# Gate projections moved behind z, their gated products kept in fp32 in three ring slots, and the retention outputs written straight into the mix

## The chip, the cores and the metric

One Trainium2 chip; the kernel runs on all eight of its cores, each with its own tokens and the same weights. The metric is the device time of one execution in microseconds, set by the slowest core. Engines: PE multiplies matrices, ACT evaluates functions from tables, DVE works element by element, POOL issues the weight loads here (and six tiny powers), SP issues the other transfers.

## What is computed

Two layers, each a mixer and a squared-ReLU MLP with modulated norms. The change lies in the mixer of layer 0, which is, cut to what matters:

```python
proj = h @ w_in
q, k, v, g, u, z = split(proj)                 # 512, 512, 1024, 1024, 512, 512 columns
o, s_fin = bidir_retention(q, k, v, ...)       # 4 heads of 256 value columns
o = o * rsqrt(mean(o * o, -1) + EPS)           # per head
ret_out = silu(g) * o
gm_out = gelu(u) * (gmlp_ws @ norm(gelu(z)) + gmlp_b)
out = concat([ret_out, gm_out]) @ w_out
```

## The kernel before

Each core holds 768 token columns (three blocks of 256). Activations lie transposed, channels on partitions, so a projection unit of 128 output channels is eight matmuls of 512 columns and eight of 256 (the two column groups GRPS). Weights stream through a ring of eight slots of 8 KB per partition. POOL issues one load after another in the order of `stream`; load i waits until load i-3 has landed (INFLIGHT) and until the piece that held its slot before (`free_order`) has been used. Slot 7 is lent at the start to a normed copy of other tokens.

Every engine runs a list written out by hand, and waits on the counters of the other engines. On PE the part around the change is: q, k, u; the k and v of other tokens; six `z_group`s with the first two `spatial`s; then a loop of twelve steps i, each with `v_group(i)`, `final_state(i-3)`, `out_T(i-5)` (the retention output j=i-5, a head and a block, in PSUM bank 3, 5 or 6), `scores(i)` and `out_stats(i-6)` (column sums of its squares, in bank 7); then the eight `g_unit`s (128 gate channels each), between which the remaining states, outputs, stats and four `modulation` units lie; then the output projection `out0` in eight column groups `mg` of twelve contraction tiles, then the MLP.

For one retention output j: ACT squares it (`o_square`, L1116), PE sums (`out_stats`), ACT takes Ln (L1125) and Exp (L1127) (`o_rms`), DVE multiplies the output by that into `onorm` in bf16 (`o_out`, L1484), which frees the bank for output j+3. For one gate unit m: ACT takes tanh(g/2) from PSUM into `gtmp` (`g_out`, L1147), DVE makes (tanh+1)*g (`gate`, L1507), which frees the gate banks, and then multiplies by `onorm` into `mixT` (L1512). The two are interleaved: `g_out(0..5)` has an `o_rms` between its two column groups, `gate(0..5)` an `o_out`. `out0` 0 and 1 start with eleven of the twelve tiles after `mixT` 6, and take the last after `mixT` 7.

Ahead of that, DVE works through `z_stats` and `z_shift` (L1417 to L1425) for six token tiles of z, copies `Sin_now` (L1466), and adds and multiplies `gm_out` (L1433, L1435); POOL raises to a power between (L361); ACT normalizes (`z_norm`, L1086).

Of the kernel before, what the change touches and what calls it, by code (L numbers as in the profile page):

```python
# [11 lines left out]
NT = 768  # L12
# [59 lines left out]
MODS_GATE = {3: (0, 4, 0), 4: (0, 4, 1), 5: (0, 2, 0), 6: (0, 2, 1)}  # L72
# [12 lines left out]
def weight_stream():  # L85

    s = [("mod", 0, 1, 0), ("mod", 0, 0, 0), ("in0", 0, IN0["q"]), ("mod", 0, 1, 1), ("mod", 0, 0, 1)]
    s += [("in0", 0, IN0[p]) for p in ("k", "u", "v0", "v1", "z", "g0", "g1")]
    s += [("mod",) + MODS_GATE[m] for m in sorted(MODS_GATE)]
    for b in range(4):  # L90
        s.append(("out0", 0, b))
        if b in (0, 1):
            s.append(("mod",) + MODS_OUT0[2 * b + 1])
    for l in (0, 1):
        if l == 1:
            placed = 0
            for m in range(8):
                while placed < (3 * m + 2) // 4 + 1:
                    s.append(("in1", 1, placed))
                    placed += 1  # L100
                if m in MODS_IN1:
# [12 lines left out]
    free += [("in0", 0, IN0["g0"])] + s[12:16] + [("in0", 0, IN0["g1"])] + s[16:]  # L114
    for key in BEHIND:
        free.remove(key)
        free.insert(free.index(BEHIND[key]) + 1, key)
    return s, free


def _build(nc, counts):
# [40 lines left out]
    hT = sb("hT", [128, 8, HW], BF16)  # L162
    ring = [sb(f"ring{i}", [128, 4096], BF16) for i in range(NSLOT)]
    ident = sb("ident", [128, 128])
# [35 lines left out]
    pos["at"] = at_tq  # L200
    gtmp = sb("gtmp", [128, 2, NT])
# [81 lines left out]
    where = {"lent": NSLOT - 1}  # L283
# [53 lines left out]
    def pool_program(pool):  # L337
        def load(i):
            if i == 0:
                for k in (0, 2, 4):  # L340
                    pool.wait_ge(*ld[f"x{k}"].at(0))
            if i >= INFLIGHT:
                pool.wait_ge(*piece_ready(stream[i - INFLIGHT]))
            if i >= NSLOT - 1:
                old = free_order[i - NSLOT + 1]
                pool.wait_ge(*(ve if old[0] == "mod" and old[1:3] in MOD_ROWS else mm).at("piece", old))
# [15 lines left out]
        for i in range(15, NP):  # L362
            load(i)


    def pe_program(pe):
# [187 lines left out]
        mm.mark("piece", "lent")  # L554
# [25 lines left out]
        def out_T(j):  # L580
# [22 lines left out]
            readers[b] = [ve.at("onorm", j)]  # L603
# [51 lines left out]
        v_group(0)  # L655
        claim(7)
        for i in range(12):
            if i > 0:
                v_group(i)
            if i < 4:  # L660
                spatial(2 + i)
            if i >= 3:
                final_state(i - 3)
            if i >= 5:
                out_T(i - 5)
            scores(i)
            if i >= 6:
                out_stats(i - 6)
        mm.mark("piece", ("in0", 0, IN0["v0"]))
        mm.mark("piece", ("in0", 0, IN0["v1"]))  # L670


        def g_unit(m, between=None):
# [4 lines left out]
            for gi in (1, 0):  # L678
# [6 lines left out]
                if between is not None and gi == 1:  # L685
                    out_stats(between)
            if m % 4 == 3:
                mm.mark("piece", ("in0", 0, IN0[p]))
            if m in MODS_GATE:
                modulation(*MODS_GATE[m], gbank[("mod",) + MODS_GATE[m]][0])  # L690

        final_state(9)
        out_T(7)
        g_unit(0, between=6)
        final_state(10)
        final_state(11)
        out_T(8)
        g_unit(1, between=7)
        out_T(9)
        g_unit(2, between=8)  # L700
        out_T(10)
        g_unit(3, between=9)
        out_T(11)
        g_unit(4, between=10)
        g_unit(5, between=11)
        readers[7] = [ac.at("rln", 11)]
        for m in range(6, 8):
            g_unit(m)
        phase_end("gate", mm)


# [57 lines left out]
        order = [8, 9, 10, 11, 0, 1, 2, 3, 4, 5, 6, 7]  # L769
        pe.wait_ge(*piece_ready(("out0", 0, 0)))  # L770
# [152 lines left out]
    def act_program(act):  # L923
# [195 lines left out]
        def o_rms(j):  # L1119
# [3 lines left out]
            if j >= 3:  # L1123
                act.wait_ge(*ve.at("onorm", j - 3))
# [14 lines left out]


        def g_out(m, between=None):
            if m >= 2:
                act.wait_ge(*ve.at("mix", m - 2))
            for gi in (1, 0):
                a, b_, c = GRPS[gi]
                act.wait_ge(*mm.at("g", m, gi))
                act.activation(gtmp[:, m % 2, a:b_], PS[gbank[("g", m)][gi]][:, 0:b_ - a], AF.Tanh, scale=0.5).then_inc(*ac.up("tanh", m, gi))  # L1147
                if between is not None and gi == 1:
                    o_rms(between)

        o_square(7)
        g_out(0, between=6)
        state_out(10)
        state_out(11)
        o_square(8)
        g_out(1, between=7)
        o_square(9)
        g_out(2, between=8)
        o_square(10)
        g_out(3, between=9)  # L1160
        o_square(11)
        g_out(4, between=10)
        g_out(5, between=11)
        for m in range(6, 8):
            g_out(m)
# [89 lines left out]
    def dve_program(dve):  # L1255
# [207 lines left out]
        gm_out(0)  # L1463
# [16 lines left out]
        def o_out(j):  # L1480
            h, blk = pair(j)
            ro = rstd[:, j % 3 * 256:(j % 3 + 1) * 256]
            dve.wait_ge(*ac.at("ror", j))
            dve.tensor_tensor(onorm[:, 2 * h:2 * h + 2, blk * 256:(blk + 1) * 256], PS[(3, 5, 6)[j % 3]][:, :].rearrange("p (e n) -> p e n", e=2),  # L1484
                              ro.unsqueeze(1).broadcast_to([128, 2, 256]), OP.mult).then_inc(*ve.up("onorm", j))

        for i in range(12):
# [3 lines left out]
            if i < 4:  # L1491
                gm_out(1 + i)
# [3 lines left out]
            if i == 4:  # L1496
                gm_out(5)
# [3 lines left out]


        def gate(m, between=None):
            for gi in (1, 0):
                a, b_, c = GRPS[gi]
                dve.wait_ge(*ac.at("tanh", m, gi))
                dve.scalar_tensor_tensor(gtmp[:, m % 2, a:b_], gtmp[:, m % 2, a:b_], 1.0, PS[gbank[("g", m)][gi]][:, 0:b_ - a], OP.add, OP.mult  # L1507
                                         ).then_inc(*ve.up("gate", m, gi))
                if between is not None and gi == 1:
                    o_out(between)  # L1510
            dve.wait_ge(*ve.at("gate", m, 0))
            dve.tensor_tensor(mixT[:, m, :], gtmp[:, m % 2, :], onorm[:, m, :], OP.mult).then_inc(*ve.up("mix", m))  # L1512

        for m in range(8):
            gate(m, between=m + 6 if m < 6 else None)
            if m in MODS_GATE:
                modulation(*MODS_GATE[m], gbank[("mod",) + MODS_GATE[m]][0])
# [182 lines left out]
    for m, banks in enumerate(((1, 4), (0, 2), (1, 4), (0, 2), (1, 4), (0, 2), (6, 5), (1, 4))):  # L1700
        gbank[("g", m)] = banks
    for m, b in zip(sorted(MODS_GATE), (3, 3, 3, 7)):
        gbank[("mod",) + MODS_GATE[m]] = (b,)
# [132 lines left out]
```

## Time and profile before

| | us |
|---|---|
| median of 3 runs (674.04 to 675.09) | 674.46 |
| the profiled execution | 669.9 |
| its span on the slowest core, core 5 | 668.9 |
| PE busy in it | 625.7 (94%) |
| DVE busy | 369.6 (55%) |
| ACT busy | 328.3 (49%) |

The span is cut into 40 equal slices of 16.7 us where a row has 40 digits; a digit is a tenth of the slice. PEclk is the clock that was granted to PE, as a share of full speed. In a timeline a line gives start, duration, engine, line of the code, operation, operands and count, and in brackets the idle time of the engine before it with what ended that idle time; the lines of one engine overlap a little, since an instruction's latency is shown and not its pitch.

### The profile page before, as it was taken

The numbers are of one execution on the slowest core, as the hardware profiler recorded it, in microseconds if no ns is written. First come the engines' busy times: TensorE is split into PE (matmuls) and PEld (weight loads), VectorE is DVE, ScalarE is ACT, GpSimd is POOL, SyncE is SP. The second block draws the span as 40 slices with busy tenths as digits, with TensorE's granted clock in tenths as the row PEclk, the third lists the DMA queues.
The fourth block names the chain that finished last, engine by engine and source line by source line (L and its number), as shares of the span: only waits on it lengthen the run. The fifth ranks groups of instructions, "written<-read, shape, count | busy, mean of one in ns | idle before, by whom it ended". The sixth has DMA issues, their size and how long they took to land.

```text
span 668.9 us, 12281 instructions; the slowest of 8 cores (664.7 to 668.9 us)
## 1 busy us (share of the span) xinstructions
PE 625.7 (94%) x4207; PEld 373.8 (56%) x4207; DVE 369.6 (55%) x782; ACT 328.3 (49%) x575; POOL 45.2 (7%) x87
## 2 busy tenths in 40 slices
PE   0699999998789999999999999999999999999994
PEld 0255654565456656556665655666565656544584
DVE  0274543955554556666997114988857676312134
ACT  0746654568854478777121214333568777410011
POOL 1000001200010000000100000000000000000000
PEclk9988999999799999999999999999999999999998
DMA  8999998726699996696899999899984577650013
GB/s 232 155 168 207 225 181 144 152 88 121 139 155 173 172 166 112 106 163 110 128 166 173 169 175 171 148 158 171 170 141 84 107 122 131 104 86 1 0 56 135
DMA packets 18877, 93.04 MB, mean 139 GB/s; under 512 B 2432, under 2 KB 6912, under 8 KB 9216
## 3 DMA queue, kind: packets, MB, share of 16 engines
q0 software_dynamic: 11088, 78.78, 70.6%
q1 hardware_dynamic: 7728, 13.47, 6.3%
q8 instruction: 35, 0.57, 0.3%
q14 instruction: 26, 0.21, 0.1%
HBM read 164.73 MB, written 6.29 MB: 256 GB/s over the span
## 4 chain that ended last, share of the span: by engine, by line
PE 83%; DMA 7%; issue 3%; DVE 3%; ACT 3%; DVEq 0%; SPq 0%; POOL 0%; ACTq 0%; POOLq 0%
PE ps L718 53%; PE ps L377 15%; PE ps L900 12%; DMA ring<-l_w_mod 5%; DMA xT<-xin 2%; PE ps L457 1%; ACT L1125 1%; DVE bst L1417 1%; ACT gtmp L1147 1%; DVE xT L1654 0%; PE ps L395 0%; PE ps L453 0%; PE ps L575 0%; PE ps L475 0%; ACT sqo L1018 0%
## 5 line engine op out<-in xcount | busy, mean ns | idle before, releaser
L718 PE MATMUL ps<-hT,ring 128*128 128x512 bf16 (+1 forms) x1408 | 231.7, 326 | 0.5 <-DVE wbias L1585 0.3
L718 PEld LDWEIGHTS ps<-hT,ring 128*128 128x128 bf16 x1408 | 137.4, 98 | 90.5 <-issue 1.0
L1587 DVE TENSOR_TENSOR tq<-ps,rstd 128x256 f32<-128x256 f32 (+1 forms) x160 | 87.0, 555 | 60.8 <-ACT aT L1195 37.5
L1192 ACT ACTIVATE rl<-tq,wbias 128x256 f32<-128x256 f32 (+1 forms) x128 | 76.3, 606 | 27.3 <-DVE tq L1587 26.1
L718 PE MATMUL ps<-aT,ring 128*128 128x512 bf16 (+1 forms) x512 | 84.2, 326 | 0.0
L900 PE MATMUL ps<-aT,ring 128*128 128x512 bf16 (+1 forms) x512 | 83.9, 326 | 0.0
L1287 DVE SCALAR_TENSOR_TENSOR prod<-ring,scB 128x1024 bf16<-128x1024 bf16 x64 | 76.0, 1217 | 0.0
L1180 ACT ACTIVATE hT<-xT,Amod 128x256 bf16<-128x256 f32 (+1 forms) x48 | 26.8, 606 | 89.4 <-DVE xT L1551 89.4
L900 PEld LDWEIGHTS ps<-aT,ring 128*128 128x128 bf16 x512 | 50.1, 98 | 33.5
L718 PEld LDWEIGHTS ps<-aT,ring 128*128 128x128 bf16 x512 | 49.9, 98 | 32.3
L1551 DVE SCALAR_TENSOR_TENSOR xT<-ps,mod,xT 128x256 f32<-128x256 f32 (+1 forms) x48 | 28.6, 614 | 53.8 <-PE ps L718 53.8
L1195 ACT ACTIVATE aT<-rl 128x768 bf16<-128x768 f32 x64 | 54.0, 843 | 5.9
L377 PE MATMUL ps<-hT,ring 128*128 128x256 bf16 (+1 forms) x256 | 46.3, 333 | 2.8 <-ACT Sfp L1107 2.8
L1663 DVE SCALAR_TENSOR_TENSOR xT<-ps,mod,xT 128x512 f32<-128x512 f32 (+1 forms) x16 | 9.9, 617 | 62.3 <-PE ps L900 60.2
L377 PEld LDWEIGHTS ps<-hT,ring 128*128 128x128 bf16 x256 | 25.3, 100 | 17.8 <-issue 4.1
L377 PE MATMUL ps<-ring,hT 128*128 128x512 bf16 x144 | 33.5, 379 | 0.0
L350 POOL DMA_DIRECT2D ring<-l_ffn_w x32 | 16.9, 528 | 229.6 <-PE ps L718 147.0
L1245 ACT ACTIVATE tq<-xT 128x512 f32<-128x512 f32 (+1 forms) x12 | 6.3, 522 | 51.2 <-DVE xT L1663 41.6
L394 PE MATMUL ps<-nsq,ones_bf 128*128 128x256 bf16 x22 | 6.8, 308 | 19.0 <-ACT nsq L936 19.0
L718 PE MATMUL ps<-mixT,ring 128*128 128x256 bf16 (+1 forms) x128 | 23.4, 326 | 0.0
L936 ACT ACTIVATE nsq<-xT 128x768 bf16<-128x768 f32 x20 | 16.3, 831 | 14.0 <-DVE xT L1551 13.1
L377 PE MATMUL ps<-scT,ring 128*128 128x2 bf16 x512 | 15.1, 163 | 8.3 <-DVE onorm L1484 4.0
(150 smaller groups left out, 657.9 us busy)
## 6 DMA issues: line engine op xcount, KB each, us to landing
ring<-l_ffn_w POOLq DMA_DIRECT2D x32, 1024.0 KB, 13.4
ring<-l_w_mod POOLq DMA_DIRECT2D x24, 1024.0 KB, 16.7
ring<-l_w_in POOLq DMA_DIRECT2D x14, 1024.0 KB, 19.1
xT<-xin SPq DMA_DIRECT2D x4, 768.0 KB, 9.7
ns<-Sfp SPq DMA_DIRECT2D x12, 256.0 KB, 3.2
ring<-l_w_out POOLq DMA_DIRECT2D x4, 768.0 KB, 9.4
xo<-xoth SPq DMA_DIRECT2D x2, 1024.0 KB, 19.1
ring<-l_w_out POOLq DMA_DIRECT2D x2, 1024.0 KB, 15.6
```

Of the source, the lines that this page charges most:

```text
L350: pool.dma_start(out=ring[where[stream[i]]][:, 0:n], in_=src).then_inc(*slot[where[stream[i]]].up(i, by=16))
L377: inst = pe.matmul(out, l, r, start=(i == 0), stop=(i == n - 1))
L718: inst = pe.matmul(PS[b][:, 0:width], w[:, k, m * 128:(m + 1) * 128], rhs(k), start=(first and k == ks[0]), stop=(last and k == ks[-1]))
L900: inst = pe.matmul(PS[b][:, 0:b_ - a], w[:, k, :], aT[:, k, a:b_], start=(k == 0), stop=(k == 31))
L936: act.activation(nsq[:, k % 2, :], xT[:, k, :], AF.Square).then_inc(*ac.up("nsq", n, k))
L1180: act.activation(hT[:, mg, a:b_], xT[:, mg, a:b_], AF.Copy, scale=Amod[:, l * 2 + ni, mg, c:c + 1]).then_inc(*ac.up("h", n, mg, gi))
L1192: act.activation(rl[:, m % 2, a:b_], tq[m % 3][:, a:b_], AF.Relu, bias=wbias[2 * l][:, m, c:c + 1]).then_inc(*ac.up("relu", l, m, gi))
L1195: act.activation(aT[:, m, :], rl[:, m % 2, :], AF.Square).then_inc(*ac.up("a", l, m))
L1287: dve.scalar_tensor_tensor(prod[:, c, :], w[:, j, :], 1.0, scB[:, c, :], OP.mult, OP.mult, accum_out=macc[:, r, j, c:c + 1]).then_inc(*ve. ...
L1551: dve.scalar_tensor_tensor(xT[:, mg, a:b_], PS[pbank[key + (mg,)] + gi][:, 0:b_ - a], mod[l][:, which * 8 + mg, c:c + 1], xT[:, mg, a:b_], ...
L1587: dve.tensor_tensor(out[:, a:b_], PS[b][:, 0:b_ - a], rstd[:, a:b_], OP.mult).then_inc(*ve.up(*sig, gi))
L1663: dve.scalar_tensor_tensor(xT[:, mg, a:b_], PS[(8 * gi + mg) % 6][:, 0:b_ - a], mod[1][:, 40 + mg, c:c + 1], xT[:, mg, a:b_], OP.mult, OP. ...
```

## The change

The eight gate units move from behind the loop to right behind z, on PE, ACT and DVE. Their tanh goes to a new fp32 tile `sg` of 24 KB per partition, which lies over ring slots 5, 6 and 7; `gate` makes (tanh+1)*g in place there. `o_out` now first multiplies the block of `sg` by the output's 1/rms in place and then multiplies the PSUM output by that, straight into `mixT`; `onorm`, `gtmp` and the product of the two are gone. Slots 5 to 7 come back to the ring after `o_out(5)` and after `o_out(11)` (LENT). The four modulations go into the loop (after steps 1 and 3) and behind it. `spatial(2..5)` and `gm_out` go between the gate units. The first two column groups of `out0` start with eight tiles (the gMLP's four and heads 0 and 1) between the last outputs. On POOL three loads move behind the six powers, and the loads' order of slots is new. Cut to that (all of the four modulations' bank numbers and the new helper `LENT` included):

```diff
+MODS_MIX = ((0, 4, 0), (0, 4, 1), (0, 2, 0), (0, 2, 1))
+LENT = ("lent5", "lent6", "lent7")
-    free = [s[0], s[1], s[3], s[4]] + [("in0", 0, IN0[p]) for p in ("q", "u", "k")] + ["lent"]
-    free += [("in0", 0, IN0[p]) for p in ("z", "v0", "v1")]
-    free += [("in0", 0, IN0["g0"])] + s[12:16] + [("in0", 0, IN0["g1"])] + s[16:]
+    free = [s[0], s[1], s[3], s[4]] + [("in0", 0, IN0[p]) for p in ("q", "z", "g0", "g1")] + s[12:14]
+    free += [("in0", 0, IN0["v0"]), ("in0", 0, IN0["v1"]), "lent5"] + s[14:16] + ["lent6", "lent7"] + s[16:]
...
+    pos["at"] = at_ring + 5 * 8192
+    sg = sb("sg", [128, 8, NT])
-    gtmp = sb("gtmp", [128, 2, NT])
...
-        for i in range(15):
+        for i in range(12):
             load(i)
...
-        for i in range(15, NP):
+        for i in range(12, NP):
             load(i)
...
-            readers[b] = [ve.at("onorm", j)]
+            readers[b] = [ve.at("mix", j)]
...
+        for m in range(8):
             g_unit(m)
-        phase_end("gate", mm)
+            if m < 4:
+                spatial(2 + m)
...
+        v_group(0)
+        claim(7)
+        for i in range(12):
+            if i > 0:
+                v_group(i)
+            if i == 5:
+                mm.mark("piece", ("in0", 0, IN0["v0"]))
+            if i >= 3:
+                final_state(i - 3)
+            if i >= 5:
+                out_T(i - 5)
+            scores(i)
+            if i >= 6:
+                out_stats(i - 6)
+            if i in (1, 3):
+                mod_mix(i // 2, 3)
+        mm.mark("piece", ("in0", 0, IN0["v1"]))
...
+        def early(mg, gi):
+            chunk(("out0", mg), gi, w, mg, (mA, mB)[gi], (512, 256)[gi], order[:8], True, False)
+
+        final_state(9)
+        out_T(7)
+        mod_mix(2, 4)
+        out_stats(6)
+        final_state(10)
+        out_T(8)
+        mod_mix(3, 1)
+        out_stats(7)
+        final_state(11)
+        out_T(9)
         pe.wait_ge(*piece_ready(("out0", 0, 0)))
-        w = piece(("out0", 0, 0))
         pe.wait_ge(*ve.at("gm", 5))
-        pe.wait_ge(*ve.at("mix", 6))
-        for mg in range(2):
-            chunk(("out0", mg), 1, w, mg, mB, 256, order[:11], True, False)
-            chunk(("out0", mg), 0, w, mg, mA, 512, order[:11], True, False)
-        pe.wait_ge(*ve.at("mix", 7))
-        for mg in range(2):
-            chunk(("out0", mg), 1, w, mg, mB, 256, order[11:], False, True)
-            chunk(("out0", mg), 0, w, mg, mA, 512, order[11:], False, True)
+        pe.wait_ge(*ve.at("mix", 5))
+        early(0, 1)
+        out_stats(8)
+        out_T(10)
+        early(0, 0)
+        out_stats(9)
+        out_T(11)
+        early(1, 0)
+        out_stats(10)
+        early(1, 1)
+        out_stats(11)
+        pe.wait_ge(*ve.at("mix", 9))
+        for gi in (0, 1):
+            if gi == 1:
+                pe.wait_ge(*ve.at("mix", 11))
+            for mg in range(2):
+                chunk(("out0", mg), gi, w, mg, (mA, mB)[gi], (512, 256)[gi], order[8:], False, True)
...
+        def g_out(m):
+            for gi in (1, 0):
+                a, b_, c = GRPS[gi]
+                act.wait_ge(*mm.at("g", m, gi))
+                act.activation(sg[:, m, a:b_], PS[gbank[("g", m)][gi]][:, 0:b_ - a], AF.Tanh, scale=0.5).then_inc(*ac.up("tanh", m, gi))
+
+        for m in range(8):
+            g_out(m)
...
+            gate_ = sg[:, 2 * h:2 * h + 2, blk * 256:(blk + 1) * 256]
             dve.wait_ge(*ac.at("ror", j))
-            dve.tensor_tensor(onorm[:, 2 * h:2 * h + 2, blk * 256:(blk + 1) * 256], PS[(3, 5, 6)[j % 3]][:, :].rearrange("p (e n) -> p e n", e=2),
-                              ro.unsqueeze(1).broadcast_to([128, 2, 256]), OP.mult).then_inc(*ve.up("onorm", j))
+            dve.tensor_tensor(gate_, gate_, rstd[:, j % 3 * 256:(j % 3 + 1) * 256].unsqueeze(1).broadcast_to([128, 2, 256]), OP.mult
+                              ).then_inc(*ve.up("weighed", j))
+            dve.wait_ge(*ve.at("weighed", j))
+            dve.tensor_tensor(mixT[:, 2 * h:2 * h + 2, blk * 256:(blk + 1) * 256], PS[(3, 5, 6)[j % 3]][:, :].rearrange("p (e n) -> p e n", e=2),
+                              gate_, OP.mult).then_inc(*ve.up("mix", j))
+            if j == 5:
+                ve.mark("piece", "lent5")
+        def gate(m):
+            for gi in (1, 0):
+                a, b_, c = GRPS[gi]
+                dve.wait_ge(*ac.at("tanh", m, gi))
+                dve.scalar_tensor_tensor(sg[:, m, a:b_], sg[:, m, a:b_], 1.0, PS[gbank[("g", m)][gi]][:, 0:b_ - a], OP.add, OP.mult
+                                         ).then_inc(*ve.up("gate", m, gi))
+        gm_out(0)
+        gm_out(1)
+        for m in range(8):
+            gate(m)
+            if m < 4:
+                gm_out(2 + m)
...
+        modulation(*MODS_MIX[2], 4)
+        o_out(6)
+        modulation(*MODS_MIX[3], 1)
+        for j in range(7, 12):
+            o_out(j)
+        ve.mark("piece", "lent6")
+        ve.mark("piece", "lent7")
...
-    for m, banks in enumerate(((1, 4), (0, 2), (1, 4), (0, 2), (1, 4), (0, 2), (6, 5), (1, 4))):
-        gbank[("g", m)] = banks
+    for m in range(8):
+        gbank[("g", m)] = ((0, 1), (2, 4))[m % 2]
```

On ACT the list behind the loop becomes `o_square` and `o_rms` in turn with `state_out(10)` and `state_out(11)` between, without gate work.

## Rows read from the trace of the kernel before

**Rows 1.** The page: granted PE clock in tenths, in 40 slices of the span.

```profile
PEclk9988999999799999999999999999999999999998
```

**Rows 2.** Timeline of PE, from z's end to the output projection.

```profile
120.21 1.89 PE L377 MATMUL ps<-ring,hT 128*128 128x512 bf16 x8
...
126.64 0.38 PE L640 MATMUL ps<-wsT,zn 128*128 128x128 bf16 x4 [0.21 <-ACT v_tok L1099]
...
155.34 0.38 PE L377 MATMUL ps<-sqR,ones_bf 128*128 128x256 bf16 x2
...
164.41 1.03 PE L377 MATMUL ps<-hT,ring 128*128 128x256 bf16 x8 [2.81 <-ACT Sfp L1107]
...
172.75 0.38 PE L377 MATMUL ps<-sqR,ones_bf 128*128 128x256 bf16 x2 [0.36 <-ACT rstd L1125]
172.96 1.89 PE L377 MATMUL ps<-hT,ring 128*128 128x512 bf16 x8
178.82 0.99 PE L377 MATMUL ps<-scT,ring 128*128 128x2 bf16 x32 [3.97 <-DVE onorm L1484]
...
189.21 0.94 PE L377 MATMUL ps<-scT,ring 128*128 128x2 bf16 x32 [0.50 <-DVE mod L1267]
...
197.80 0.60 PE L718 MATMUL ps<-gmT,ring 128*128 128x256 bf16 x4 [1.63 <-DVE gtmp L1507]
...
205.60 0.94 PE L377 MATMUL ps<-scT,ring 128*128 128x2 bf16 x32
```

**Rows 3.** Busy time by stretch (PE, PEld, DVE, ACT, POOL, then granted PE clock, DMA).

```profile
126.00:157.00 31.00, 30.69 (x213) 20.17 (x211) 21.38 (x37) 19.55 (x39) 0.72 (x2) 1.00 0.40 110
...
178.80:182.20 3.40, 3.38 (x45) 2.65 (x46) 2.02 (x6) 1.58 (x3) 0.53 (x1) 0.50 0.99 201
182.20:185.00 2.80, 2.80 (x14) 1.30 (x13) 0.42 (x1) 2.32 (x4) 0.00 (x0) 0.72 0.96 149
```

**Rows 4.** Chain of waits around PE's longest idle time: start, us, what.

```profile
175.70 1.28 ACT L1125
...
176.99 0.39 ACT rstd L1125
...
177.47 0.42 ACT rstd L1127
...
177.99 0.70 DVE onorm L1484
```

**Rows 5.** Groups by line and shape, 90 to 200 us: busy, mean ns, idle before.

```profile
L1125 ACT ACT_TABLE_LOAD x7 | 9.0, 1283 | 0.2
L1147 ACT ACT_TABLE_LOAD x7 | 9.0, 1283 | 0.3 <-PE ps L377 0.2
...
L1484 DVE TENSOR_TENSOR onorm<-ps,rstd 128x512 bf16<-128x512 f32 x12 | 8.3, 692 | 10.8 <-ACT rstd L1127 10.8
...
L1512 DVE TENSOR_TENSOR mixT<-gtmp,onorm 128x768 bf16<-128x768 f32 x8 | 7.7, 958 | 1.2 <-DVE gtmp L1507 0.5
...
L1507 DVE SCALAR_TENSOR_TENSOR gtmp<-gtmp,ps 128x256 f32<-128x256 f32 x8 | 3.3, 416 | 2.7 <-ACT gtmp L1147 2.6
```

**Rows 6.** Timeline of DVE behind z.

```profile
121.87 0.68 DVE L1417 BATCH_NORM_STATS2 bst<-zg 128x6 f32<-128x512 f32 x1
...
124.79 0.16 DVE L1425 SCALAR_TENSOR_TENSOR bst<-bst 128x1 f32<-128x1 f32 x1 [0.44 <-POOL bst L361]
124.89 0.70 DVE L1433 TENSOR_TENSOR ps<-ps,gbB 128x512 f32<-128x512 f32 x1
...
126.30 0.68 DVE L1477 TENSOR_TENSOR PT<-ps,Mm 128x512 bf16<-128x512 f32 x1
```

**Rows 7.** Timeline of POOL: weight loads issued, and what each waited for.

```profile
206.31 0.53 POOL L350 DMA_DIRECT2D ring<-l_ffn_w x1 [9.06 <-PE ps L718]
...
220.32 0.53 POOL L350 DMA_DIRECT2D ring<-l_w_mod x1 [4.89 <-DMA ring<-l_ffn_w]
```

**Rows 8.** All weight loads together: time from issue to landing.

```profile
DMA to landing us min/median/max: 7.6/16.4/26.5
```

More of the change, by code:

```diff
@@ L71 @@
 IN0 = {"q": 0, "k": 1, "v0": 2, "v1": 3, "g0": 4, "g1": 5, "u": 6, "z": 7}
-MODS_GATE = {3: (0, 4, 0), 4: (0, 4, 1), 5: (0, 2, 0), 6: (0, 2, 1)}
+MODS_MIX = ((0, 4, 0), (0, 4, 1), (0, 2, 0), (0, 2, 1))
+LENT = ("lent5", "lent6", "lent7")
 MODS_OUT0 = {1: (0, 3, 0), 3: (0, 3, 1)}
@@ L88, in weight_stream @@
     s += [("in0", 0, IN0[p]) for p in ("k", "u", "v0", "v1", "z", "g0", "g1")]
-    s += [("mod",) + MODS_GATE[m] for m in sorted(MODS_GATE)]
+    s += [("mod",) + m for m in MODS_MIX]
     for b in range(4):
@@ L162, in _build @@
     hT = sb("hT", [128, 8, HW], BF16)
+    at_ring = pos["at"]
     ring = [sb(f"ring{i}", [128, 4096], BF16) for i in range(NSLOT)]
+    after_ring = pos["at"]
+    pos["at"] = at_ring + 5 * 8192
+    sg = sb("sg", [128, 8, NT])
+    assert pos["at"] == after_ring
     ident = sb("ident", [128, 128])
@@ L198, in _build @@
     Sfp2 = sb("Sfp2", [128, 2, 256])
-    pos["at"] = at_tq
-    gtmp = sb("gtmp", [128, 2, NT])
     pos["at"] = at_tq
@@ L282, in _build @@
     NP = len(stream)
-    where = {"lent": NSLOT - 1}
+    where = {name: 5 + i for i, name in enumerate(LENT)}
     fill = {}
@@ L345, in load @@
                 old = free_order[i - NSLOT + 1]
-                pool.wait_ge(*(ve if old[0] == "mod" and old[1:3] in MOD_ROWS else mm).at("piece", old))
+                pool.wait_ge(*(ve if old in LENT or old[0] == "mod" and old[1:3] in MOD_ROWS else mm).at("piece", old))
             kind, l, *rest = stream[i]
@@ L553, in pe_program @@
         mm.mark("piece", ("in0", 0, IN0["k"]))
-        mm.mark("piece", "lent")
         def v_group(i):
@@ L652, in pe_program, with g_unit @@
         mm.mark("piece", ("in0", 0, IN0["z"]))
[L655 to L673, printed above, removed]
+        def g_unit(m):
             p = f"g{m // 4}"
@@ L684, in g_unit, with mod_mix @@
                 readers[b] = [ve.at("gate", m, gi)]
-                if between is not None and gi == 1:
-                    out_stats(between)
             if m % 4 == 3:
                 mm.mark("piece", ("in0", 0, IN0[p]))
[L689 to L707, printed above, removed]
-            g_unit(m)
-        phase_end("gate", mm)
+        for m in range(8):
+            g_unit(m)
+            if m < 4:
+                spatial(2 + m)
+        def mod_mix(i, b):
+            modulation(*MODS_MIX[i], b)
+        v_group(0)
[15 more added lines that the diff above has]
+        mm.mark("piece", ("in0", 0, IN0["v1"]))
         def chunk(key, gi, w, m, rhs, width, ks, first, last):
@@ L769, in pe_program @@
         order = [8, 9, 10, 11, 0, 1, 2, 3, 4, 5, 6, 7]
+        w = piece(("out0", 0, 0))
+        def early(mg, gi):
[10 more added lines that the diff above has]
+        out_T(9)
         pe.wait_ge(*piece_ready(("out0", 0, 0)))
-        w = piece(("out0", 0, 0))
         pe.wait_ge(*ve.at("gm", 5))
-        pe.wait_ge(*ve.at("mix", 6))
-        for mg in range(2):
-            chunk(("out0", mg), 1, w, mg, mB, 256, order[:11], True, False)
-            chunk(("out0", mg), 0, w, mg, mA, 512, order[:11], True, False)
-        pe.wait_ge(*ve.at("mix", 7))
-        for mg in range(2):
-            chunk(("out0", mg), 1, w, mg, mB, 256, order[11:], False, True)
-            chunk(("out0", mg), 0, w, mg, mA, 512, order[11:], False, True)
+        pe.wait_ge(*ve.at("mix", 5))
[9 more added lines that the diff above has]
+        out_stats(11)
+        readers[7] = [ac.at("rln", 11)]
+        phase_end("gate", mm)
+        pe.wait_ge(*ve.at("mix", 9))
[4 more added lines that the diff above has]
+                chunk(("out0", mg), gi, w, mg, (mA, mB)[gi], (512, 256)[gi], order[8:], False, True)
         for mg in range(8):
@@ L1123, in o_rms @@
             if j >= 3:
-                act.wait_ge(*ve.at("onorm", j - 3))
+                act.wait_ge(*ve.at("weighed", j - 3))
             act.activation(ro, PS[7][:, j % 2 * 256:(j % 2 + 1) * 256], AF.Ln, scale=4.0 / 256.0, bias=4.0 * EPS).then_inc(*ac.up("rln", j))
@@ L1138, in act_program @@
         state_out(9)
[L1141 to L1149, printed above, removed]
         o_square(7)
-        g_out(0, between=6)
+        o_rms(6)
         state_out(10)
+        o_square(8)
+        o_rms(7)
         state_out(11)
-        o_square(8)
-        g_out(1, between=7)
         o_square(9)
-        g_out(2, between=8)
+        o_rms(8)
         o_square(10)
-        g_out(3, between=9)
+        o_rms(9)
         o_square(11)
[L1162 to L1165, printed above, removed]
+        o_rms(10)
+        o_rms(11)
         phase_end("gate", ac)
@@ L1462, in dve_program @@
         z_shift(3)
-        gm_out(0)
         z_stats(5)
@@ L1481, in o_out @@
             h, blk = pair(j)
-            ro = rstd[:, j % 3 * 256:(j % 3 + 1) * 256]
+            gate_ = sg[:, 2 * h:2 * h + 2, blk * 256:(blk + 1) * 256]
             dve.wait_ge(*ac.at("ror", j))
-            dve.tensor_tensor(onorm[:, 2 * h:2 * h + 2, blk * 256:(blk + 1) * 256], PS[(3, 5, 6)[j % 3]][:, :].rearrange("p (e n) -> p e n", e=2),
-                              ro.unsqueeze(1).broadcast_to([128, 2, 256]), OP.mult).then_inc(*ve.up("onorm", j))
+            dve.tensor_tensor(gate_, gate_, rstd[:, j % 3 * 256:(j % 3 + 1) * 256].unsqueeze(1).broadcast_to([128, 2, 256]), OP.mult
[17 more added lines that the diff above has]
+                gm_out(2 + m)
         for i in range(12):
@@ L1490, in dve_program @@
                 dve.tensor_copy(v_tok[:, i % 6, i // 6 * 512:i // 6 * 512 + 512], PS[vbank[("v", i)]][:, :]).then_inc(*ve.up("v", i))
-            if i < 4:
-                gm_out(1 + i)
             if i >= 3 and state(i - 3)[1] < 2:
@@ L1495, in dve_program @@
             mask(i)
-            if i == 4:
-                gm_out(5)
+            if i in (1, 3):
+                modulation(*MODS_MIX[i // 2], 3)
             if i >= 6:
@@ L1500, in dve_program @@
         Sin_next_out(9)
[L1503 to L1517, printed above, removed]
+        modulation(*MODS_MIX[2], 4)
[5 more added lines that the diff above has]
+        ve.mark("piece", "lent7")
         phase_end("gate", ve)
@@ L1699, in _build @@
         vbank[("St", f)] = b
-    for m, banks in enumerate(((1, 4), (0, 2), (1, 4), (0, 2), (1, 4), (0, 2), (6, 5), (1, 4))):
-        gbank[("g", m)] = banks
-    for m, b in zip(sorted(MODS_GATE), (3, 3, 3, 7)):
-        gbank[("mod",) + MODS_GATE[m]] = (b,)
+    for m in range(8):
+        gbank[("g", m)] = ((0, 1), (2, 4))[m % 2]
     pairs = []
```

## The prediction

> **What bounds the kernel now.** PE is busy for 94% of the span (the table above), so a change pays by what it takes out of PE's idle or slowed time, and by nothing else. I read first the granted clock over the span: one slice behind the start stands out, the eleventh (167 to 184 us), with 7 tenths [rows 1]. Then PE's own timeline through that stretch, looking only at the idle times in brackets. Behind the loop, whose last instruction starts at 155.34, PE waits 2.81, 0.36, 3.97, 0.50 and 1.63 us, 9.27 us in all; in the 35 us of the loop before that there is one wait of 0.21 [rows 2]. So the gate stage is the one place here where PE isn't the bound. Third, the busy time by stretch: right behind the longest wait PE ran at a granted clock of 0.50 of full speed, that is at 1.2 GHz in place of 2.4, and then at 0.72 [rows 3]. What it did before the fell clock was to sit idle for 3.97 us [rows 2]. Last, what holds PE: the chain of waits through that idle time is a table load on ACT, Ln, Exp, the product on DVE, then PE [rows 4]. The groups say how often: ACT loads a table 7 times ahead of Ln and 7 times ahead of tanh, 1.283 us each, 18.0 us, with almost no idle time of ACT before them [rows 5]. ACT is the bound of the gate stage, by switching between two functions that don't share a table there.
>
> **The waits that go.** With all sixteen tanh ahead of the first Ln, the seven loads before tanh go and six of the seven before Ln. The Ln, Exp, square and product that remain for one output take far less than PE's work on it (the tail, below). I take the whole 9.27 us as gone, and the 0.21 us behind z too, since that place is built anew: 9.48 us. The clock: 3.38 us of PE work at 0.50 would have taken 1.69 us at full clock, and 2.80 us at 0.72 would have taken 2.02; that gives back 1.69 + 0.78 = 2.47 us [rows 3], if no idle time as long as the 3.97 us comes anew. Gross gain 11.95 us.
>
> **The gate units behind z.** PE's work is unchanged: eight matmuls of 256 columns take 1.03 us and eight of 512 take 1.89, each with the last one's tail; two matmuls of 256 last 0.38 while the next instruction starts 0.21 behind them, so the tail is 0.17 [rows 2]. A unit is 0.87 + 1.73 = 2.6 us, eight are 20.8. The units have two pairs of banks, so unit 2 needs the DVE gate of unit 0, and that is queued on DVE behind z's statistics, the copy of `Sin_now`, and the first two `gm_out`. PE's first piece of work behind z starts at 120.21 [rows 2]; two units and two `spatial`s (0.22 each) later PE is at 125.85 and wants bank 1. DVE: the last z shift started at 124.79 behind a wait for POOL, and one `gm_out` (124.89 to the next instruction at 126.30) takes 1.41 us [rows 6]. The change takes `gm_out(0)` out from ahead of the last statistics, which started at 121.87 [rows 6]; they then wait for z's last GELU instead, so I count 0.95 us of the 1.41: the shift ends near 124.0. Two `gm_out` end at 126.8, the gate of 256 columns takes 0.42 [rows 5], and PE goes on at 127.2: a wait of **1.35 us**. ACT is free for tanh at about 125.0 and isn't last. From there DVE needs 1.41 + 1.1 a unit against PE's 2.6 + 0.22, so PE leads and the wait isn't repeated; `gm_out` is over with unit 3. The ends: 0 if DVE runs ahead of that order, and 3.6 if nothing is gained on the shift (0.95) and ACT has to load a table in front of tanh that nothing hides (1.28). I take 1.35, since it goes by the nearest rows.
>
> **The loop.** It loses four `spatial`s and gains two modulations of PE, which only move. DVE loses five `gm_out` (7.1 us) and gets six more products; the product of two fp32 tiles in SBUF isn't in the trace, its nearest rows are 692 ns for 512 columns from PSUM and 958 ns for 768 columns in SBUF [rows 5], so 0.69 us. Over all twelve outputs DVE pays 8.3 us for that, and saves 7.7 for the eight products with `onorm`. In the loop DVE is busy 21.38 of 31.00 us [rows 3] and falls to about 18: cost nothing, covered by two loop steps (6.5 us) between an output and the next use of its bank. If that cover were gone, each of six outputs would cost PE up to 0.69, 4.1 us in all.
>
> **The tail.** Outputs 7 to 11 now have per output 0.6 (square) + 0.22 (sums) + 0.9 (Ln and Exp, 0.39 and 0.42 with gaps [rows 4]) + 1.45 (two dependent products [rows 5]) and about 0.5 between engines, 3.7 us until the bank is free. PE has three banks and, with the early tiles of `out0` between, about 2.4 us of work per output, 7 us for three: covered, with 0.2 us left over where output 10 wants the bank of output 7. At the very end nothing is left to cover with but eight matmuls of 512 columns (1.73): behind the last sums come Ln and Exp (0.9) and two products that queue behind those of output 10 (1.85 to the end), 2.75 us, so PE waits 1.0. Sum **1.2 us**. The ends: 0, if the products overlap, and 3.6, if the chain of three outputs is 0.7 longer each and the last one isn't overlapped at all (1.5).
>
> **The ring and POOL.** Three slots are lent until `o_out(5)` and `o_out(11)`. POOL's loads 12 to 14, the modulations' first pieces, go behind the six powers, which wait on DVE; load 12 now waits for z to be used up (120.2) and then for the last power, about 123.9. It is wanted after step 1 of the loop, near 147: 23 us. Load 18, the second piece of `out0`, waits for the end of the loop. From there to its use PE has the 50.05 us between 155.55 and 205.60 [rows 2] less 9.27 of waits, 2.47 of clock, 20.8 of gate units and 1.6 for two modulations, and on top 1.2 of new waits and 0.8 for the modulation at 205.60: 17.9 us. A weight load landed in 7.6 to 26.5 us, the median in 16.4 [rows 8]; with three in flight one took 14.0 us (issued at 206.31; POOL waited for its landing until 220.32) [rows 7], and load 18 starts alone. I cost it at nothing. Without cover it costs its landing time less 17.9. The first MLP weights wait for `o_out(11)` and have six column groups of `out0` (12 x 0.325 = 3.9 us each) before them, 23.4 us, and the tail's end; the three loads in flight, 14 to 18 us, fit.
>
> **The sum.** 9.48 + 2.47 - 1.35 - 1.2 = 9.4 us. The profiled execution of 669.9 us becomes 660.5. The median of the runs shown is 4.6 us above it; the same waits stand in every execution, so I take the same off: 674.46 - 9.4 = **665.1 us**.
>
> **The rivals.**
> - *The chains give half of it back.* Both new waits at their upper ends, 3.6 and 3.6: 11.95 - 7.2 = 4.75, 669.7 us. For it: both chains run through three engines, and the gates of unit 0 stand behind everything that DVE still does for z. Against it: every length is from a row. Chance 0.17.
> - *The new waits vanish.* 674.46 - 11.95 = 662.5. DVE would have to be 1.35 us ahead of its rows. Chance 0.07.
> - *Tanh isn't in GELU's table,* and the edit doesn't do what it says. ACT then loads once more, 1.283 us [rows 5], before the first tanh: from 125.0 to 126.3. DVE comes to the first gate at 126.8, so most is hidden; at worst all of it shows, 666.4. The Trainium skill (ScalarE: Activation LUTs, "Table sets: the hidden batching unit") lists tanh with the sets of exp and sigmoid, and the set of GELU apart from that of its tanh approximation; by it the load would come. No row here has the two together. Chance 0.06.
> - *The weights come late.* Load 18 takes the longest landing in the trace, 26.5 us [rows 8], against 17.9: PE waits 8.6 us, 673.7, within 0.2% of before. For it: three slots less, and two more loads follow it within 3 us. Against it: 14.0 us with three in flight [rows 7]. Chance 0.04.
> - *PE slows down in the gate units, and the kernel gets slower.* If PE waited a little at every unit for its bank pair and the clock fell to 1.2 GHz as it did at 178.8 [rows 3], the 20.8 us of gate work would take twice as long: 685.9 us. It decides from where more than half of that work runs at 1.2 GHz, since 9.4 and the 1.35 us that 0.2% make are 10.8. For it: the fall to 0.50 in the same kind of work [rows 3]. Against it: the loop, which goes round its banks at every step, ran 30.69 of 31.00 us at a granted clock of 1.00 [rows 3], and the idle time before the fall was 3.97 us where I expect one of 1.35. The Trainium skill (TensorE: Matmul & The Clock Gate, "A second HAM failure mode: psum-queue depth-cycling") tells of a kernel whose clock swung because PE idled briefly between groups as it cycled through PSUM banks; by it this rival is the case, and the loop's row speaks against it. Chance 0.04.
>
> **How the numbers follow.** Forecast 0.62, and the chances above. Faster by over 0.2% (1.35 us, about what a measurement of this kernel can tell from no change): 0.62 + 0.17 + 0.07 + 0.06 = 0.92; same 0.04; slower 0.04. The range takes in the bounds of the two new waits, 662.5 to 669.7, with half a microsecond on either side, the spread of the runs shown: 662.0 to 670.2. The late weights and the slow clock stay out.
>
> **What would show it.** In the changed profile: one table load ahead of Ln and none or one ahead of tanh, in place of 14. PE's timeline with one wait of about 1.35 us ahead of the third gate unit, released by DVE, one of about 1.0 us inside `out0` 0 and 1, and none of over 0.5 us between; granted clock 1.00 from 126 us to the MLP. The output projection's first modulation near 196 us, where it stood at 205.60. No wait of PE on a weight load. I am wrong if PE waits at every gate unit, if it waits on a ring load, or if the freed 9 us come back as idle time behind the output projection.

## The result and the profile after

The changed kernel took 688.52 us (median of 4 runs, 687.66 to 689.83) against 674.62 for the kernel before: a ratio of 1.0209, interval 1.0188 to 1.0229. It is 2.1% slower; 665.1 us was forecast. The profiled execution took 689.83 us, with a span of 688.8 us on core 0.

What was to go did go. The groups by line of the changed kernel (busy, mean ns of one, idle before) have one table load ahead of Ln and none ahead of tanh, where [rows 5] has seven and seven; the other load in the stretch stands ahead of GELU (L1086), and the sixteen tanh (L1112) follow on that. The two products per output (L1490, L1493) stand with the price that was worked out.

```profile
L1086 ACT ACT_TABLE_LOAD x1 | 1.3, 1283 | 0.0
L1145 ACT ACT_TABLE_LOAD x1 | 1.3, 1283 | 0.0
...
L1112 ACT ACTIVATE sg<-ps 128x512 f32<-128x512 f32 x8 | 4.8, 596 | 8.1 <-PE ps L380 8.1
L1112 ACT ACTIVATE sg<-ps 128x256 f32<-128x256 f32 x8 | 3.0, 380 | 3.9 <-PE ps L380 3.9
...
L1490 DVE TENSOR_TENSOR sg<-sg,rstd 128x512 f32<-128x512 f32 x12 | 8.3, 691 | 7.8 <-ACT rstd L1147 7.8
L1493 DVE TENSOR_TENSOR mixT<-ps,sg 128x512 bf16<-128x512 f32 x12 | 8.3, 692 | 1.2
```

PE's timeline of the changed kernel, the main lines with an idle time ahead of them and the first modulation of the output projection (206.79), answers to [rows 2]:

```profile
126.00 2.76 PE L380 MATMUL ps<-hT,ring 128*128 128x256 bf16 x16 [1.24 <-DVE sg L1502]
...
170.98 0.58 PE L577 MATMUL ps<-qk 128*128 128x256 bf16 x2 [6.80 <-DVE PT L1482]
...
172.46 3.62 PE L380 MATMUL ps<-ring,hT 128*128 128x512 bf16 x8
...
196.56 0.60 PE L380 MATMUL ps<-PT,v_tok 128*128 128x256 bf16 x4 [0.76 <-ACT rstd L1145]
...
205.92 1.03 PE L704 MATMUL ps<-mixT,ring 128*128 128x256 bf16 x8 [1.05 <-DVE identb L1552]
206.79 0.94 PE L380 MATMUL ps<-scT,ring 128*128 128x2 bf16 x32
...
234.20 1.01 PE L704 MATMUL ps<-gmT,ring 128*128 128x256 bf16 x4 [13.94 <-DVE xT L1564]
```

The waits of 1.24 and 1.05 us were forecast, as 1.35 and 1.0. Those of 6.80 us, in the loop, and of 13.94 us, in the output projection, were not. Behind each PE works at a lowered clock, while the gate units and the loop's start ran at a granted clock of 1.00; the busy times by stretch (columns as in [rows 3]):

```profile
126.00:163.90 37.90, 37.59 (x286) 23.47 (x292) 18.86 (x40) 12.13 (x23) 2.65 (x5) 1.00 0.77 135
...
172.46:178.00 5.54, 5.54 (x22) 2.78 (x21) 3.84 (x6) 2.74 (x6) 0.00 (x0) 0.55 0.15 53
...
234.20:240.40 6.20, 6.20 (x25) 3.25 (x26) 3.98 (x8) 4.10 (x7) 0.53 (x1) 0.62 1.04 168
```

At 0.55 and 0.62 of full clock that is 5.54 x 0.45 = 2.5 and 6.20 x 0.38 = 2.4 us more. Who holds DVE, on which PE waits, is told by the chain of waits (start, us, what):

```profile
151.83 17.08 DMA ns<-Sfp
...
195.01 37.60 DMA ns<-Sfp
...
232.70 0.06 DVE tq L1542
```

Both are stores of final states (`ns` from `Sfp`), issued by SP. ACT copies state f into one of three buffers and first waits until store f-3 has landed: the store of state 0, issued at 151.83, took 17.08 us, and ACT stood in front of state 3 with everything that was queued behind it, the next state that DVE needs, and behind that on DVE the masks for PE. State 11 lies in the third buffer, under the tile `tq2` in which the residual adds up squares; its store, issued at 195.01, took 37.60 us, DVE waited for it in the residual (L1541; the kernel before has the same wait), and PE for the bank that DVE didn't empty. The waits by who waited (us in total, times, longest):

```profile
DVE tq L1542 <- DMA ns<-Sfp: 20.2, 1, 20.2
...
ACT Sfp L1127 <- DMA ns<-Sfp: 9.0, 1, 9.0
```

In the kernel before, the same twelve stores landed in 2.1 to 15.7 us, the median in 3.2:

```profile
DMA to landing us min/median/max: 2.1/3.2/15.7
```

The reason stands in POOL's timeline of the kernel before: behind the load of 124.64 it issued none until 156.26, and nine of the twelve stores, from 130.66 to 155.23, fell into that pause (the second view is SP's stores within it).

```profile
124.64 0.57 POOL L350 DMA_DIRECT2D ring<-l_w_mod  x1
156.26 0.53 POOL L350 DMA_DIRECT2D ring<-l_w_out  x1 [31.05 <-PE ps L377]
...
L327 SPq DMA_DIRECT2D ns<-Sfp x9: 372/372/394, 130.7 to 155.2; - x9
```

In the changed kernel the stores come later with the loop, from 151.83 to 195.01 in place of 130.66 to 164.82, and weight loads are issued around the first of them and again around the last:

```profile
142.75 0.53 POOL L353 DMA_DIRECT2D ring<-l_w_mod  x1 [10.09 <-PE ps L380]
147.42 0.53 POOL L353 DMA_DIRECT2D ring<-l_w_mod  x1 [4.14 <-PE ps L380]
152.55 0.53 POOL L353 DMA_DIRECT2D ring<-l_w_out  x1 [4.60 <-PE ps L380]
...
188.63 0.53 POOL L353 DMA_DIRECT2D ring<-l_w_out  x1 [31.43 <-PE ps L380]
191.32 0.53 POOL L353 DMA_DIRECT2D ring<-l_w_mod  x1 [2.15 <-DVE mod L1273]
191.87 0.53 POOL L353 DMA_DIRECT2D ring<-l_w_out  x1
```

### The profile page after: what moved, and what is told of

It reads as the page before. It is cut to its first block, busy times and chain, and to the rows that moved or that the text cites. A ratio compares the mean times of both kernels' runs of the same rounds, so it can differ in the third digit from the quotient of the medians.

```text
span 688.8 us, 12206 instructions; the slowest of 8 cores (676.0 to 688.8 us)
## 1 busy us (share of the span) xinstructions
PE 629.4 (91%) x4143; PEld 375.9 (55%) x4207; DVE 370.2 (54%) x786; ACT 310.6 (45%) x561; POOL 45.4 (7%) x87
## 2 busy tenths in 40 slices
DMA packets 18877, 93.04 MB, mean 135 GB/s; under 512 B 2432, under 2 KB 6912, under 8 KB 9216
## 3 DMA queue, kind: packets, MB, share of 16 engines
q0 software_dynamic: 11088, 78.78, 68.0%
## 4 chain that ended last, share of the span: by engine, by line
PE 78%; DMA 15%; issue 3%; DVE 2%; ACT 1%; DVEq 0%; SPq 0%; POOL 0%; ACTq 0%; POOLq 0%
PE ps L704 49%; PE ps L380 15%; PE ps L911 12%; DMA ns<-Sfp 8%; DMA ring<-l_w_mod 5%; DMA xT<-xin 1%; DVE xT L1667 0%; PE ps L460 0%; PE ps L398 0%; PE ps L478 0%; PE ps L456 0%; ACT sqo L1029 0%; PE ps L545 0%; PE ps L397 0%; PE ps L577 0%
## 5 line engine op out<-in xcount | busy, mean ns | idle before, releaser
L704 PE MATMUL ps<-aT,ring 128*128 128x256 bf16 (+1 forms) x504 | 83.8, 325 | 0.4
L911 PE MATMUL ps<-aT,ring 128*128 128x512 bf16 (+1 forms) x507 | 83.6, 325 | 0.3
L704 PE MATMUL ps<-gmT,ring 128*128 128x256 bf16 (+1 forms) x60 | 13.4, 348 | 14.6 <-DVE xT L1564 13.9
L704 PE MATMUL ps<-mixT,ring 128*128 128x256 bf16 (+1 forms) x128 | 24.8, 337 | 1.1 <-DVE identb L1552 1.1
L397 PE MATMUL ps<-nsq,ones_bf 128*128 128x256 bf16 x22 | 6.9, 313 | 18.6 <-DVE tp L1266 17.5
L704 PE MATMUL ps<-mix1T,ring 128*128 128x512 bf16 (+1 forms) x125 | 22.3, 338 | 0.8 <-DVE mix1T L1635 0.6
```

Of the source, the lines that this page charges most:

```text
L397: pe.matmul(PS[7][:, 0:256], ones_bf[:, :], nsq[:, k % 2, 512:768], start=(k == first), stop=(k == 7))
L704: inst = pe.matmul(PS[b][:, 0:width], w[:, k, m * 128:(m + 1) * 128], rhs(k), start=(first and k == ks[0]), stop=(last and k == ks[-1]))
L911: inst = pe.matmul(PS[b][:, 0:b_ - a], w[:, k, :], aT[:, k, a:b_], start=(k == 0), stop=(k == 31))
```

## The experiments

Theory A: the loss is the two waits for state stores, which are late since the change puts weight loads beside them. Theory B: the lent slots squeeze the weight stream itself. Theory C: the stores cost by their traffic. All ratios are to the kernel before on the same chip; on the three chips used here its median was 669.8 to 671.1 us. The chip of the first result was slower (674.62), and the change itself was measured on that one alone, so only ratios are set side by side.

| run | ratio | interval |
|---|---|---|
| the change | 1.0209 | 1.0188 to 1.0229 |
| a_nostores: the change, no state stores | 0.9849 | 0.9834 to 0.9864 |
| b_nostores: before, no state stores | 0.9998 | 0.9989 to 1.0007 |
| a_both: the change, ten state buffers | 0.9882 | 0.9865 to 0.9898 |
| a_loop: buffers for the loop only | 1.0086 | 1.0066 to 1.0106 |
| a_end: last stores moved only | 1.0025 | 1.0013 to 1.0037 |
| a_one: weight loads one at a time | 1.0051 | 1.0031 to 1.0071 |
| a_two: two at a time | 1.0093 | 1.0064 to 1.0123 |
| a_rows2k: stores in runs of 2 KB | 0.9937 | 0.9922 to 0.9952 |
| a_order: a_both and another order on DVE | 0.9851 | 0.9834 to 0.9867 |
| a_best: a_order and runs of 2 KB | 0.9863 | 0.9845 to 0.9881 |

**The stores left out, in the changed kernel and in the kernel before.** In these two the final states are not written out.

```diff
-        for f in range(12):
-            h, blk = state(f)
-            sp.wait_ge(*ac.at("S_final", f))
-            sp.dma_start(out=ns_out[blk, :, h]...
...
-                act.wait_ge(*st_ns[f % 3].at(f - 3))
...
-                    dve.wait_ge(*st_ns[2].at(11))
```

> The changed kernel without the twelve stores of the final states and without the waits on them (the state output is not written). Theory A (ACT and DVE wait for state stores that land late, and PE behind them): in the changed profile PE waits 6.8 us on a mask and 13.9 us on a residual, and works at lowered clock behind each, about 2.9 and 2.3 us lost; all of it goes, 688.5 - 25.9 = 662.6 us, range 661 to 667, and no wait of PE over 1.5 us between 110 and 240 us. Theory B (the three lent slots squeeze the weight stream, the stores only show it): PE then waits for a weight piece or for something else in the same places, and the time stays above 674 us.

> The kernel before without the same stores and waits (the state output is not written). Theory A: nothing in the kernel before waits for a store long enough to hold PE, so 674.6 us, within 0.5 us; a store costs nothing by itself. Theory C (the stores cost time by the traffic that they are, in either kernel): at least 2 us faster than 674.6.

The changed kernel without stores is 1.5% faster than the one before, 659.61 us against 669.8; the kernel before without them is unchanged. So the stores' traffic cost the kernel before nothing, the lent slots hold nobody up when no store is there (B falls), and the whole loss of the change, with the gain that it hid, hangs on the stores, by their waits (A) or their traffic beside more loads (C). What is left of PE's waits there (who waited, us in total, times, longest):

```profile
PE ps L374 <- DVE sg L1493: 1.2, 1, 1.2
PE ps L698 <- DVE identb L1541: 1.1, 1, 1.1
PE ps L374 <- ACT rstd L1138: 0.7, 1, 0.7
PE ps L374 <- DVE mod L1264: 0.5, 1, 0.5
PE ps L698 <- DVE mixT L1484: 0.4, 1, 0.4
```

**The stores kept, the waits taken away.** States go to ten places: the three buffers (the third, P2, lies under `tq2`), three in the tile of normed z, which is used up by then (T), and four in the decay masks of heads that are done (M). The first nine never wait for a store of three earlier, and the last ones lie where nobody writes before the MLP.

```diff
+STATE_IN = 'S0 S1 T0 T1 T2 P2 M0 M1 S0 S1 M2 M3'.split()
...
-            act.activation(Sfp[f % 3][:, :, :], ...
+            act.activation(Sbuf[STATE_IN[f]][:, :, :], ...
...
-                    dve.wait_ge(*st_ns[2].at(11))
+                    dve.wait_ge(*st_ns[5].at(5))
...
-                    for j in (9, 10, 11):
-                        dve.wait_ge(*st_ns[j % 3].at(j))
```

> The changed kernel, all stores kept, with ten state buffers in place of three: the first nine outputs no longer wait for a store of three earlier, the last ones lie where nobody writes before the MLP, and DVE's two waits on the last stores in the residual are gone. Theory A: as without stores, 662 to 667 us, though single stores still take 15 to 40 us to land. Theory B: above 674 us. Theory C: some us slower than the run without stores.

1.2% faster than before, with all stores, which land no sooner than in the change:

```profile
DMA to landing us min/median/max: 2.1/13.3/35.7
```

A late store costs next to nothing when nobody waits for it, and C falls but for a remainder: 0.3 points lie between this and the run without stores, whose interval ends at 0.9864 where this one begins at 0.9865. What of that is traffic stays open.

**One half of that each.** The list of places is `S0 S1 P2 T0 T1 T2 M0 M1 S0 M2 S1 P2` for the loop only, with both DVE waits kept, and `S0 S1 P2 S0 S1 P2 S0 S1 M0 S0 S1 M3` for the end only, with the loop's waits kept.

> The changed kernel with more state buffers for the loop only (the first nine outputs and two of the last three don't wait for a store), the last store still under the tile that DVE's residual sum writes. Theory A: the first wait of PE (6.8 us and about 2.9 of lowered clock) goes, the second stays or grows, since PE comes to it sooner while the last store lands no sooner: PE waits 12 to 20 us on a residual. Time 1.0% to 2.1% below the changed kernel, so -1% to +1% against the kernel before. If the first wait were only a shadow of the second (or the other way round), the time would be that of the changed kernel, +2.1%.

> The changed kernel with its three buffers in turn for the loop, and only the last output and one other moved to places that nobody writes before the MLP; DVE's two waits on the last stores gone. Theory A: the wait of PE in the loop stays at 5 to 9 us with the lowered clock behind it, the one behind the output projection's fourth group goes with its 2.3 us of clock: 16 us less than the changed kernel, -0.8% to 0% against the kernel before. The run with both edits stood at -1.2%.

PE's waits in the first, with the last store taking 39.29 us in the chain of waits:

```profile
PE ps L713 <- DVE xT L1579: 15.6, 1, 15.6
```

and in the second, with 18.41 us for the first store:

```profile
PE ps L586 <- DVE PT L1494: 8.1, 1, 8.1
```

So they are two waits, not one: the edit for the loop takes 1.2 points off (1.0209 to 1.0086), the one for the end 1.8 (1.0209 to 1.0025), both 3.3. The end-only run came out above the -0.8% to 0% that were expected. Its loop wait of 8.1 us in place of 6.8 is 0.2 points of that; the edit gave 1.8 points, 12 us, where 16 us were expected, and the rest of the difference stays open.

**Fewer weight loads beside the stores.** The buffers and waits of the change stay; POOL waits for the landing of the load before (or two before) in place of three before, for loads 14 to 23.

```diff
-                pool.wait_ge(*piece_ready(stream[i - INFLIGHT]))
+                pool.wait_ge(*piece_ready(stream[i - (1 if 14 <= i < 24 else INFLIGHT)]))
```

> The changed kernel with its three buffers, but weight loads 14 to 23 go one at a time instead of three. Theory A1 (a store lands late because several weight loads are in flight beside it): first store under 10 us where it took 17.1, last one under 15 where it took 37.6; both waits of PE shrink by more than half, 668 to 680 us. Theory A2 (stores are late for a reason of their own): both landings and both waits unchanged, 688 us or more.

> The changed kernel with its three buffers, weight loads 14 to 23 two at a time. Theory A1 (the landing of a store goes by how many weight loads are in flight): between the runs with one (longest store 10.8 us) and three (37.6): the longest store lands in 18 to 28 us, and PE's two waits lie between, too; time -0.5% to +1.2% against the kernel before. If only the first load in flight mattered, the longest store would stay near 37 us.

With one load in flight the stores landed within 10.8 us, and ACT waited 3.6 us for stores in all, DVE not at all:

```profile
DMA to landing us min/median/max: 3.2/7.6/10.8
```

PE then waits for weights instead, 7.6 us in all, and the run is 0.5% slower than the kernel before although its stores land early:

```profile
PE ps L704 <- DMA ring<-l_ffn_w: 5.9, 2, 5.5
...
PE ps L704 <- DMA ring<-l_w_out: 1.7, 1, 1.7
```

With two loads in flight:

```profile
DMA to landing us min/median/max: 2.2/10.7/32.7
```

The longest landing, 32.7 us, is above the 18 to 28 that were expected: the step lies between one load and two, not evenly between one and three. That weight loads in flight make the stores late (A1) is shown by the run with one. That a store's landing goes by their number is not: the packet counts in the last section speak for something else, the breaks between loads.

**Half the packets.** A store has one run of 2 KB per partition in place of two of 1 KB.

```diff
-    ns_out = nc.dram_tensor("ns", [3, 2, 4, 128, 256], ...
+    ns_out = nc.dram_tensor("ns", [3, 4, 128, 2, 256], ...
```

> The changed kernel with the state output laid out so that a store has one run of 2 KB per partition in place of two of 1 KB: half the packets, the same bytes and the same waits. Theory D (a store gets a turn per packet among the packets of the weight loads): the landing of a late store falls to about half, the first from 17.1 to 8 or 9 us and the last from 37.6 to about 19, and both waits of PE fall by more than half: 0% to -1% against the kernel before. Theory E (a store shares by bytes): landings and time as in the changed kernel, +2.1%.

The whole program has 17341 packets in place of 18877: 12 stores with 128 fewer each, at the same 93.04 MB.

```profile
DMA packets 17341, 93.04 MB, mean 140 GB/s; under 512 B 2432, under 2 KB 3840, under 8 KB 7680
```

The longest landing fell from 37.6 to 21.5 us, and the store of state 0 in the chain of waits from 17.08 to 11.91, where 8 or 9 were expected. PE's wait in the loop fell from 6.80 to 1.6 us, and the one on a residual is gone:

```profile
PE ps L577 <- DVE PT L1482: 1.6, 1, 1.6
```

With the same three buffers and the same waits the kernel is 0.6% faster than before: a store's landing goes by its packets more than by its bytes (D, though it is somewhat above the half).

**A better version of both.** DVE makes the gate of unit 0 ahead of the second gMLP product, on top of the ten places.

```diff
         gm_out(0)
-        gm_out(1)
         for m in range(8):
             gate(m)
-            if m < 4:
-                gm_out(2 + m)
+            if m < 5:
+                gm_out(1 + m)
```

> The changed kernel with both buffer edits, and on DVE the gate of unit 0 ahead of the second gMLP product instead of behind it. The prediction's term for the wait behind z was 1.35 us and rested on that order: the wait of 1.2 us ahead of the third gate unit goes to under 0.2, nothing else moves, and the time is 1.0 to 1.3 us (0.15% to 0.2%) below the run with both buffer edits alone, that is about -1.35% against the kernel before.

> The changed kernel with both buffer edits, the gate of unit 0 ahead of the second gMLP product, and stores in runs of 2 KB. With nobody waiting for a store its landing should not matter any more: -1.3% to -1.7% against the kernel before, as the run with both buffer edits and the DVE order (-1.5%). If shorter stores still help (fewer packets beside the weight loads), below -1.7%.

The wait ahead of the third gate unit is gone; what is left in PE's waits of the first of these:

```profile
PE ps L713 <- DVE identb L1566: 1.1, 1, 1.1
PE ps L389 <- ACT rstd L1157: 0.7, 1, 0.7
PE ps L389 <- DVE mod L1288: 0.5, 1, 0.5
PE ps L713 <- DVE mixT L1508: 0.4, 1, 0.4
```

1.5% faster than the kernel before, 0.3 points below the ten places alone, where 0.15 to 0.2 were expected; the two intervals overlap, so the size of this step is not measured, only the wait that went. The shorter runs on top of that add nothing (0.9863, the intervals overlap): once nobody waits for a store, its packets don't matter.

## Why the prediction was wrong, by its own steps

- **The step that failed is the part on the ring and POOL, "I cost it at nothing".** It followed each moved weight load to its own reader, and priced the leads (23 us, 17.9 us) against landings of weight loads. It did not look at what else is in the DMA queues while the moved loads run: SP's state stores, which the kernel before had in a pause of POOL of 31 us, and which two engines wait for. The change edited nothing on SP, so SP was not in the sum; but it moved SP's neighbours, and with the loop the stores themselves: the last was issued at 164.82, 46 us before DVE wrote over its tile at 211.24, and is now issued at 195.01, 17.5 us before DVE comes to it. Price, from the profile of the slowest core: 6.80 + 2.5 us in the loop and 13.94 + 2.4 at the end, 25.6 in all; by the ratios, 3.3 to 3.6 points (1.0209 to 0.9882 and to 0.9849).
- **None of the rivals was this one.** A slower kernel had a chance of 0.04, but for the clock in the gate units. The late weights were priced as PE waiting for a weight, and from 105 to 260 us PE waited for none. The clock did fall, but behind long waits, as in [rows 3], and not in the gate units: from 126.00 to 163.90 it was granted in full.
- **The waits that go** and the table loads went as worked out: one load ahead of Ln and none ahead of tanh, so the rival of tanh missing from GELU's table falls. The Trainium skill (ScalarE: Activation LUTs, "Table sets: the hidden batching unit") lists tanh with the sets of exp and sigmoid. The rows of the changed kernel show sixteen tanh behind GELU without a load, and decide.
- **Behind z** 1.24 us (1.35), and the order on DVE was its cause, as a_order shows. **The end** 1.05 (1.0). In between 0.49 (ended by a modulation on DVE), 0.76 (by Ln on ACT) and 0.40 (by `mixT` on DVE) where 0.2 was forecast: a little more of the chains shows than was counted.
- **The sum without its blind spot** was near. From the second `spatial` to the output projection's first modulation the changed kernel without stores takes 195.86 - 118.11 = 77.75 us on its slowest core, and the kernel before 205.60 [rows 2] - 119.98 = 85.62:

```profile
118.11 0.39 PE L636 MATMUL ps<-wsT,zn 128*128 128x128 bf16 x4
195.86 0.94 PE L374 MATMUL ps<-scT,ring 128*128 128x2 bf16 x32
...
119.98 0.39 PE L640 MATMUL ps<-wsT,zn 128*128 128x128 bf16 x4
```

  That is 7.9 us of the 9.4 forecast; 1.3 of the difference are the small waits. Over all eight cores the kernel before took 85.2 to 87.2 us here, with stores and without, and the changed kernel without stores 77.8, so 7.4 to 9.5 us. The ratio of 0.9849 lies beside the forecast 665.1 / 674.46 = 0.986.

## What to carry to other kernels

When a change moves a transfer in time, list everything that is in flight where it goes to and where it comes from, on all queues, and who waits for those; a short landing time in a profile can be the work of a pause elsewhere, and the row to look at is the issuing engine's idle stretch. A wait that costs nothing today (store f-3 in a ring of three buffers, a store under a tile that is written 46 us later) is a bet on that landing time. The longest landing in the trace before, 15.7 us, would have shown the wait in the loop, where ACT came to state 3 about 8 us behind the first store; the one at the end had 17.5 us and shows only if the stores in line are counted, as below. Buffers that outlast the store were worth more here than quicker stores, and dead tiles can give the room.

## What was not expected of the hardware

A store of 256 KB took 37.6 us beside weight loads, and 2.1 in the kernel before with none in flight. The page of the kernel before gives the weight queue 11088 packets in 70.6% of 16 engines' span, 0.68 us each; a store's 256 packets are 16 to an engine. If each waited for one weight packet, a store would take 16 x 0.68 = 10.9 us (an estimate from these rows).

The changed kernel's trace bears that out with three loads in flight, and the 37.6 us are not one store's own time. From 196 to 228 us the weight queue (q0) and the queue of the stores (q1) moved nearly the same number of packets, and the last three stores, issued at 189.74, 192.02 and 195.01, landed one behind the other, about 11 and 13 us apart (packets, MB, share of 16 engines; then those three landings):

```profile
q0 software_dynamic: 738, 4.81, 94.5%
q1 hardware_dynamic: 749, 0.73, 8.2%
...
DMA to landing us min/median/max: 18.6/27.3/37.6
```

With runs of 2 KB, half the packets, the same three stores were issued at 185.06, 187.46 and 190.41 and landed about 6 us apart:

```profile
DMA to landing us min/median/max: 14.4/18.3/21.5
```

With one load at a time there are breaks, since the next load is issued when the one before has landed. In one of them, from 162.0 to 164.5 us, the waiting stores went through:

```profile
q1 hardware_dynamic: 721, 0.69, 78.8%
q0 software_dynamic: 9, 0.01, 1.7%
```

So the counts speak for one store packet to one weight packet, with two loads in flight too (299 to 317 from 190 to 204 us of that run), and for stores lined up behind each other until the loads leave a break. That the breaks are what helped in the run with one load is read from these counts; no run has one load in flight and no break. With two loads the 32.7 us is again the last of three stores in a row; why it is not shorter stays open.

The Trainium skill (DMA: Bandwidth & Descriptors, "Queues, rings and completion order") says that a DMA engine goes round the queues that have work, one whole packet at a time, and that a packet typically holds about 9 to 17 descriptors. The trace agrees as to equal turns, 738 packets to 749; whether a packet of the profile is one such packet is not shown here.
